# A hybrid decoder layer in float32 on eight cores: the order of the first two projection blocks, and the split of the early landing ring

## The chip, the cores and the metric

One Trainium2 chip, all 8 of its cores, one launch. The time is the device time of the slowest core in microseconds (us). No core talks to another: each computes 64 of the 256 output rows for one half of the output columns, so the eight programs are the same and differ only in their data.

## The reference

One layer, batch 1, 256 tokens, model width 2048, float32 throughout:

```python
h = rms_norm(x, norm1_g)
proj = einsum('bsd,de->bse', h, w_in)
# cb, cc, cx: short gated conv;  aq, ak, av: sliding-window attention;
# gq, gk, gv, gz, gb, ga: gated delta rule (the recurrence)
yc = rms_norm(cb * conv3(cc * cx))
ya = rms_norm(window_attention(rms_norm(aq), rms_norm(ak), av, sinks))
q, k, v = silu(conv4(concat(gq, gk, gv)))
yg = rms_norm(gated_delta_rule(q, k, v, gb, ga)) * silu(gz)
x = x + einsum(concat(yc, ya, yg), w_out)
h2 = rms_norm(x, norm2_g)
x = x + einsum(relu(einsum(h2, w_up))**2, w_down)
```

## The kernel before

**Weights as a stream.** All weights of the core's half pass once through SBUF in 328 chunks of 256 rows by 512 columns (512 KB). `LOADS` puts two chunks into one transfer from chunk 16 to six before the end (1 MB). SyncE issues the transfers in the order of the chunks (L451 to L465). Before each it waits until the fifth transfer before it has landed (`FLYING = 5`, the semaphores `raw_loaded`), and until TensorE is done with the chunk that lay in the slot (`chunk_done`, L451). The slots are laid out by `slots_of` (L59): `RING` of them (18 chunks) are free from the start; those of `LATE` (8) and `HI` (6) lie over tensors that the first stages use, and take chunks only once 72 chunks are done (`TAIL_END`); `SPARE` (4) come later still. From then on 32, later 36 chunks can lie in SBUF.

**The projection, blocks of 8 chunks.** `BLOCKS` gives the order in which TensorE goes through `w_in`: first `kv` (keys and values of the attention and the recurrence's two gate columns, 272 columns instead of 512, with weights of its own, `w_kv`), then `gk`, `gv`, `gq` (the recurrence's first keys, values, queries), then `aq` and eight more. The blocks `kv`, `gk` and `gv` are needed for all 256 tokens at a precision that TensorE reaches in three passes: each weight is split into a high half, made by ScalarE (`hi_of`, L587, into `w_hi`), and the rest, made by VectorE (`lo_of`, L858, in place), and a chunk is 12 matmuls (L1188 to L1190). `w_hi` has `HI` slots: the high half of the n-th split chunk waits until the chunk `HI` places before it is done (`hi_free`). ScalarE and VectorE do the split for chunk c + 3 at their step c (`AHEAD = 3`). The other blocks are needed for the core's own 64 tokens and a few before them, and take 4 or 8 matmuls a chunk.

**Each engine's queue is written out by chunk.** Every engine runs a loop over the chunk number c, and what belongs to a finished block stands in `side_work(c)` at fixed steps: ScalarE copies the block out of PSUM (`copy_block`), TensorE turns it (`turn_block`, at step `turn_block_at(b)`), ScalarE and VectorE take the four taps of the causal convolution (L710, L1017). After `kv` come the norm of the keys and the gates at the steps `A_KV` + 1, 2, 3 and on. A block's accumulators are one of two pairs of PSUM banks (`main[:, b % 2]`); block b may start when the pair of block b - 2 is free (`pair_free`). Four more banks are called `side`; the recurrence uses all of them later, from step 62 on.

**The root of the first norm.** The norm of x is applied after the product, as a factor `rstd` of each token, when a block is copied. ScalarE squares the four tiles of x at its steps 4, 5, 6, 7 (L597), GpSimd adds them up in three additions (L514, the first after two squares, the second after all four), TensorE sums over the partitions at its step `CPB + KV_LATE - 1` = 10 (L1321, 16 matmuls of one column, waits for `x_sq_added`), ScalarE makes the root at step 11 (L838) and then copies block 0.

**The recurrence** runs twice (four heads each) as side work at steps 62 to 126. It needs the gates as rows of a DRAM tensor: SyncE stores them behind the load of chunk 40 (`ROWS_OUT`, it waits for `gate_copied`) and fetches them behind that of chunk 44 (`ROWS_BACK`, it waits for `gate_stored`); ScalarE fetches the second half at step 86 (`ROWS_AT`).

```python
def hi_free(c):
    n = SPLIT.index(c)
    return SPLIT[n - HI] + 1 if n >= HI else 0
```

After the projection the kernel goes through `w_out` (chunks 104 to 135) and the MLP (136 to 327), with 4 matmuls a chunk.

## Time and profile before

| what | us |
|---|---|
| median of 3 runs | 577.26 (576.04 to 577.61) |
| the profiled execution, its own time | 578.37 |
| its span on the slowest core (core 6) | 576.6 |
| spans of the eight cores | 570.6 to 576.6 |
| TensorE busy | 471.9 (82%) |
| VectorE, ScalarE, GpSimd busy | 173.8, 144.7, 66.6 |
| weights and inputs moved | 175.71 MB, mean 305 GB/s |

The page cuts the span into 40 slices of 14.4 us; a digit is the busy share in tenths:

```profile
PE   2999998998999999788999999666666666666667
PEclk9999999999999999899999999999999989999999
DMA  7999779989846999999999999999999999999994
```

TensorE (PE) is full up to slice 25 and less full after it; the DMA engines are full from slice 14 on, and have holes before it.

### The profile page before, as it was taken

The numbers are of one execution on the slowest core, as the hardware profiler recorded it, in microseconds if no ns is written. First come the engines' busy times: TensorE is split into PE (matmuls) and PEld (weight loads), VectorE is DVE, ScalarE is ACT, GpSimd is POOL, SyncE is SP. The second block draws the span as 40 slices with busy tenths as digits, with TensorE's granted clock in tenths as the row PEclk, the third lists the DMA queues.
The fourth block names the chain that finished last, engine by engine and source line by source line (L and its number), as shares of the span: only waits on it lengthen the run. The fifth ranks groups of instructions, "written<-read, shape, count | busy, mean of one in ns | idle before, by whom it ended". The sixth has DMA issues, their size and how long they took to land.

```text
span 576.6 us, 7508 instructions; the slowest of 8 cores (570.6 to 576.6 us)
## 1 busy us (share of the span) xinstructions
PE 471.9 (82%) x3100; PEld 237.1 (41%) x3100; DVE 173.8 (30%) x302; ACT 144.7 (25%) x252; POOL 66.6 (12%) x90
## 2 busy tenths in 40 slices
PE   2999998998999999788999999666666666666667
PEld 2987844853685453254544333111211121122213
DVE  2886734435656750576413000000000000000000
ACT  4964317436912151502113111000000000000001
POOL 1198501000303100232000000000000000000000
PEclk9999999999999999899999999999999989999999
DMA  7999779989846999999999999999999999999994
GB/s 213 314 332 324 236 257 245 342 282 323 290 146 195 322 334 254 343 360 328 317 284 314 338 332 339 334 333 331 339 334 334 334 337 338 331 335 338 338 325 144
DMA packets 28178, 175.71 MB, mean 305 GB/s; under 512 B 3024, under 2 KB 5616, under 8 KB 8560
## 3 DMA queue, kind: packets, MB, share of 16 engines
q1 hardware_dynamic: 27424, 173.44, 91.0%
q10 hardware_dynamic: 720, 1.79, 1.7%
q8 instruction: 24, 0.39, 0.3%
q14 instruction: 10, 0.08, 0.1%
HBM read 174.94 MB, written 0.28 MB: 304 GB/s over the span
## 4 chain that ended last, share of the span: by engine, by line
DMA 53%; PE 32%; DVE 5%; ACT 5%; issue 2%; POOL 1%; SPq 1%; ACTq 0%; DVEq 0%
DMA landing<-in_weights 24%; DMA late_landing<-in_weights 10%; DMA hi_landing<-in_weights 8%; PE main L1195 8%; DMA spare_landing<-in_weights 5%; PE side L1213 5%; PE main L1188 4%; PE main L1190 4%; PE main L1189 4%; DMA buf<-gate_rows 3%; DMA landing<-in_w_kv 2%; PE main L1201 1%; POOL x_sb L514 1%; ACT w_hi L587 1%; DVE gdn_k L1017 1%
## 5 line engine op out<-in xcount | busy, mean ns | idle before, releaser
L900 DVE TENSOR_TENSOR mix<-q_sq 128x256 f32<-128x256 f32 x16 | 6.8, 426 | 246.2 <-ACT q_sq L781 246.2
L1188 PE MATMUL main<-w_hi,h_hi 128*128 128x512 f32 (+1 forms) x160 | 62.2, 389 | 13.4 <-DVE ring L856 11.0
L1195 PE MATMUL main<-landing,mix 128*64 128x512 f32 x248 | 61.1, 599 | 13.9 <-DMA landing<-in_weights 12.2
L1195 PE MATMUL side<-landing,h_own 128*64 128x512 f32 x216 | 52.1, 615 | 19.7 <-DMA landing<-in_weights 19.7
L1190 PE MATMUL main<-w_hi,h_lo 128*128 128x512 f32 (+1 forms) x160 | 60.2, 376 | 0.0
L1189 PE MATMUL main<-ring,h_hi 128*128 128x512 f32 (+1 forms) x160 | 60.1, 376 | 0.0
L788 ACT ACTIVATE tok<-side,rstd 128x512 f32<-128x512 f32 x16 | 11.0, 687 | 192.3 <-PE side L1195 192.3
L858 DVE TENSOR_TENSOR ring<-landing,w_hi 128x1024 fp32r<-128x1024 f32 x32 | 43.4, 1367 | 27.0 <-ACT w_hi L587 26.9
L1195 PE MATMUL main<-landing,h_own 128*64 128x512 f32 x200 | 49.5, 599 | 0.0
L1195 PE MATMUL side<-late_landing,h_own 128*64 128x512 f32 x120 | 28.6, 602 | 13.8 <-DMA late_landing<-in_weights 13.8
L1188 PEld LDWEIGHTS main<-w_hi,h_hi 128*128 128x128 f32 x160 | 31.2, 195 | 21.0 <-issue 12.2
L1195 PEld LDWEIGHTS side<-landing,h_own 128*64 128x64 f32 x216 | 14.9, 139 | 54.5 <-issue 34.7
L1190 PEld LDWEIGHTS main<-w_hi,h_lo 128*128 128x128 f32 x160 | 31.1, 194 | 5.3
L1189 PEld LDWEIGHTS main<-ring,h_hi 128*128 128x128 f32 x160 | 31.2, 195 | 4.5
L587 ACT ACTIVATE w_hi<-landing 128x1024 fp32r<-128x1024 f32 x32 | 32.9, 1052 | 0.8 <-DMA landing<-in_weights 0.6
L1195 PEld LDWEIGHTS main<-landing,mix 128*64 128x64 f32 x248 | 16.2, 136 | 37.7 <-issue 28.2
L1195 PE MATMUL side<-spare_landing,h_own 128*64 128x512 f32 x96 | 22.9, 601 | 9.2 <-DMA spare_landing<-in_weights 9.2
L1195 PE MATMUL side<-hi_landing,h_own 128*64 128x512 f32 x80 | 19.1, 601 | 11.4 <-DMA hi_landing<-in_weights 11.4
L803 ACT ACTIVATE buf<-side 128x512 f32<-128x512 f32 x12 | 7.2, 598 | 70.1 <-PE side L1213 46.1
L542 POOL TENSOR_TENSOR buf<-buf,joins 128x512 f32<-128x512 f32 x12 | 16.5, 1374 | 61.4 <-DVE buf L1108 32.6
L1195 PEld LDWEIGHTS side<-late_landing,h_own 128*64 128x64 f32 x120 | 7.5, 136 | 34.6 <-DMA late_landing<-in_weights 24.3
L1195 PE MATMUL main<-late_landing,mix 128*64 128x512 f32 x72 | 16.8, 596 | 5.8 <-DMA late_landing<-in_weights 5.8
(261 smaller groups left out, 551.3 us busy)
## 6 DMA issues: line engine op xcount, KB each, us to landing
landing<-in_weights SPq DMA_DIRECT2D x92, 1024.0 KB, 15.5
late_landing<-in_weights SPq DMA_DIRECT2D x28, 1024.0 KB, 15.6
hi_landing<-in_weights SPq DMA_DIRECT2D x21, 1024.0 KB, 15.9
spare_landing<-in_weights SPq DMA_DIRECT2D x12, 1024.0 KB, 15.7
landing<-in_weights SPq DMA_DIRECT2D x14, 512.0 KB, 8.2
landing<-in_w_kv SPq DMA_DIRECT2D x8, 272.0 KB, 8.6
buf<-in_x_t SPq DMA_DIRECT2D x4, 512.0 KB, 9.1
buf<-gate_rows SPq DMA_DIRECT2D x2, 512.0 KB, 10.4
```

Source lines behind the costliest of these rows:

```text
L514: pool.tensor_tensor(buf[to], buf[to], buf[other], ALU.add).then_inc(x_sq_added, 1)
L542: pool.tensor_tensor(tiles(part(l), CT), tiles(comb, CT), over(joins[:, l], CT), ALU.mult).then_inc(gdn_Al, 1)
L587: act.activation(high(c), raw(c), ACT.Copy).then_inc(hi_ready, 1)
L788: act.activation(tok[:, f % 2], side[:, 2 + f % 2], ACT.Copy, scale=rstd2[:, 0:1]).then_inc(hid_copied, 1)
L803: act.activation(y_sb, side[:, 0], ACT.Copy).then_inc(gdn_Ysb, 1)
L858: dve.tensor_tensor(low(c), raw(c), high(c).bitcast(F32), ALU.subtract).then_inc(lo_ready, 1)
L900: dve.tensor_tensor(hid[:, f % 2], relu, relu, ALU.mult).then_inc(hid_ready, 1)
L1188: pe.matmul(o, hi, w_h, start=k == 0, stop=False)
L1189: pe.matmul(o, hi, w_l, start=False, stop=False)
L1190: return pe.matmul(o, lo, w_h, start=False, stop=k == KT - 1)
L1195: return pe.matmul(tiles(bank, CT)[rows], left, raw(c)[:, j * CT:(j + 1) * CT], start=first, stop=last)
L1213: ins = pe.matmul(o[rows], left[:, rows], right, start=start, stop=stop)
```

## The change

1. The recurrence's first keys, `gk`, become block 0, and `kv` block 1. The 8 chunks of 272 columns are then chunks 8 to 15.
2. `kv` is accumulated, copied and turned in the banks `side[:, 0:2]`, not in a pair of `main`; block 0 uses pair 1, block 2 pair 0, and the wait on `pair_free` is counted without `kv`.
3. The root of the norm is wanted earlier against the chunks: `KV_LATE = 3` becomes `ROOT_LATE = 1`. TensorE sums the squares at its step 8 instead of 10, ScalarE makes the root and copies block 0 at step 9 instead of 11. The squares stay at ScalarE's steps 4 to 7.
4. The steps after `kv` move: `A_KV` is 17 instead of 12, so the gates are stored from step 26 instead of 21. `ROWS_OUT` and `ROWS_BACK` stay at 40 and 44.
5. `RING` is 20 instead of 18 and `HI` 4 instead of 6. Until 72 chunks are done, 20 chunks can lie in SBUF instead of 18; after that it is 32 and 36 as before. The high half of split chunk n now waits for split chunk n - 4.

The diff, without the places where only the name of a PSUM pair changes, and without the host's packing of the weights, which follows the new order:

```diff
 
-RING, LATE, HI, SPARE = 18, 8, 6, 4
+RING, LATE, HI, SPARE = 20, 8, 4, 4
 FIRST_PAIR, LAST_PAIRS = 16, 6
...
     gd_k, gd_v, gd_z = gd_q + gdn_w, gd_q + 2 * gdn_w, gd_q + 3 * gdn_w
-    return [("kv", at_k),
-            ("gk", gd_k), ("gv", gd_v), ("gq", gd_q),
+    return [("gk", gd_k),
+            ("kv", at_k),
+            ("gv", gd_v), ("gq", gd_q),
             ("aq", at_q),
...
     NBLK = len(BLOCKS)
-    AT_KV, AT_AQ, AT_Z, AT_CC, AT_CX, AT_CB = 0, 4, 6, 10, 11, 12
-    CONV_BLOCKS = [1, 2, 3, 5, 8, 9]
+    AT_KV, AT_AQ, AT_Z, AT_CC, AT_CX, AT_CB = 1, 4, 6, 10, 11, 12
+    CONV_BLOCKS = [0, 2, 3, 5, 8, 9]
+    PAIR = [1 if b == 0 else b % 2 for b in range(NBLK)]
     WHOLE = ("kv", "gk", "gv")
...
 
-    KV_LATE = 3
-    A_KV = CPB + 1 + KV_LATE
+    ROOT_LATE = 1
+    A_KV = CPB * (AT_KV + 1) + 1
     A_Q = CPB * (AT_AQ + 1)
...
 
-        def pair_ps(i):
-            return main[:, i % 2].rearrange("p m n -> p (m n)")
+        def pair_ps(b):
+            return main[:, PAIR[b]].rearrange("p m n -> p (m n)")
+
+        def of_kv(c):
+            return c // CPB == AT_KV
 
...
         def turn_block_at(b):
+            if b == 0:
+                return after(b) + ROOT_LATE + 2
             if b == AT_KV:
-                return after(b) + 3 + KV_LATE
+                return after(b) + 3
             return after(b) + (0 if BLOCKS[b][0] in ("gz", "cc", "cx", "cb") else 1)
...
             t = slots(c, 1)[:, 0]
-            if c < CPB:
+            if of_kv(c):
                 return t[:, :, 0:KVW + BA]
...
                     sp.wait_ge(att_o, 2)
-                if c < CPB:
-                    sp.dma_start(raw(c), w_kv[c].rearrange("p (j n) -> p j n", j=KPC)).then_inc(
+                if of_kv(c):
+                    sp.dma_start(raw(c), w_kv[c - CPB * AT_KV].rearrange("p (j n) -> p j n", j=KPC)).then_inc(
                         raw_loaded[u % FLYING], 16)
...
                     n, size = len(LOADS[u]), P * KPC * NB
-                    source = weights[(c - CPB) * size:(c - CPB + n) * size]
+                    first = c if c < CPB * AT_KV else c - CPB
+                    source = weights[first * size:(first + n) * size]
                     sp.dma_start(slots(c, n).rearrange("p u j n -> p (u j n)"), source.rearrange("(p x) -> p x", p=P)).then_inc(
...
                 for m in (1,) if kind in FOLDED else range(MT):
-                    ps, scale = main[:, b % 2, m], rstd[:, m:m + 1]
+                    ps, scale = main[:, PAIR[b], m], rstd[:, m:m + 1]
                     if b == AT_KV:
+                        ps = side[:, m]
                         keys = ps[:, 0:KV * DA].rearrange("p (k d) -> p k d", d=DA)
...
                 for b in range(NBLK):
-                    if c == after(b) + (KV_LATE if b == AT_KV else 0):
+                    if c == after(b) + (ROOT_LATE if b == 0 else 0):
                         copy_block(b)
 
-                if c == after(AT_KV) + KV_LATE:
+                if c == after(AT_KV):
                     act.wait_ge(blk_copied, AT_KV + 1)
...
                     square(c - CPB // 2)
-                if c == CPB + KV_LATE:
+                if c == CPB + ROOT_LATE:
                     act.wait_ge(ssum_ready, 1)
...
                                       ALU.mult).then_inc(att_scaled, 1)
-                if c == A_KV + 4:
-                    dve.wait_ge(att_qk, 1)
-                    dve.engine_nop().then_inc(pair_free, 1)
-
                 if c == A_KV + 8:
...
                 if c == A_KV + 1:
-                    dve.wait_ge(blk_copied, 1)
+                    dve.wait_ge(blk_copied, AT_KV + 1)
                     b_in = ba[:, :, 0:HG].rearrange("p m h -> p h m")
...
                 hi, lo = h_hi[:, k, m * P:(m + 1) * P], h_lo[:, k, m * P:(m + 1) * P]
-                if c < CPB:
+                if of_kv(c):
                     w_h, w_l = (w[:, j] for w in narrow(c))
-                    o = main[:, b % 2, m, 0:width(c)]
+                    o = side[:, m, 0:width(c)]
                 else:
                     w_h, w_l = (w[:, j * CT:(j + 1) * CT] for w in (high(c), low(c)))
-                    o = tiles(main[:, b % 2, m], CT)
+                    o = tiles(main[:, PAIR[b], m], CT)
                 pe.matmul(o, hi, w_h, start=k == 0, stop=False)
...
                 b, i = c // CPB, c % CPB
-                if i == 0 and b >= 2:
-                    pe.wait_ge(pair_free, b - 1)
+                if i == 0 and b > AT_KV + 1:
+                    pe.wait_ge(pair_free, b - 2)
                 if b == 0:
...
                         turn_block(b, c)
-                if c == CPB + KV_LATE - 1:
+                if c == CPB + ROOT_LATE - 1:
                     pe.wait_ge(x_sq_added, NCB - 1)
```

**ScalarE, from step 4 to the root.** What stands in a row: the line, the operation, what it writes and reads, and the semaphores that the row waits for. L585 and L587 (changed: L593 and L595) are the high halves, of 272 and of 512 columns, L597 (L605) the squares, L838 (L847) the root. Before:

```order
L585 ACTIVATE w_hi<-landing 128x2x272 [waits chunk_done,raw_loaded2]
L597 ACTIVATE x_sb<-buf 128x1024 [waits xt_loaded0]
L587 ACTIVATE w_hi<-landing 128x1024 [waits chunk_done,raw_loaded3]
L597 ACTIVATE x_sb<-buf 128x1024 [waits xt_loaded1]
L587 ACTIVATE w_hi<-landing 128x1024 [waits chunk_done,raw_loaded4]
L597 ACTIVATE x_sb<-buf 128x1024 [waits xt_loaded2]
L587 ACTIVATE w_hi<-landing 128x1024 [waits chunk_done,raw_loaded0]
L597 ACTIVATE x_sb<-buf 128x1024 [waits xt_loaded3]
L587 ACTIVATE w_hi<-landing 128x1024 [waits chunk_done,raw_loaded1]
L587 ACTIVATE w_hi<-landing 128x1024 [waits chunk_done,raw_loaded2]
L587 ACTIVATE w_hi<-landing 128x1024 [waits chunk_done,raw_loaded3]
L838 ACTIVATE rstd<-side,eps_col 128x2 [waits ssum_ready]
```

With the change:

```order
L595 ACTIVATE w_hi<-landing 128x1024 [waits chunk_done,raw_loaded2]
L605 ACTIVATE x_sb<-buf 128x1024 [waits xt_loaded0]
L593 ACTIVATE w_hi<-landing 128x2x272 [waits chunk_done,raw_loaded3]
L605 ACTIVATE x_sb<-buf 128x1024 [waits xt_loaded1]
L593 ACTIVATE w_hi<-landing 128x2x272 [waits chunk_done,raw_loaded4]
L605 ACTIVATE x_sb<-buf 128x1024 [waits xt_loaded2]
L593 ACTIVATE w_hi<-landing 128x2x272 [waits chunk_done,raw_loaded0]
L605 ACTIVATE x_sb<-buf 128x1024 [waits xt_loaded3]
L593 ACTIVATE w_hi<-landing 128x2x272 [waits chunk_done,raw_loaded1]
L847 ACTIVATE rstd<-side,eps_col 128x2 [waits ssum_ready]
```

The squares stand at the same steps, between the same chunks' high halves (chunks 7, 8, 9 and 10 ahead of the four squares), but `HI = 4` changes what these wait for: before, the high half of chunk 10 waited for 5 chunks to be done, now for 7, and those of chunks 7, 8 and 9 for 4, 5 and 6 instead of 2, 3 and 4. These chunks were narrow ones, and are now full ones up to chunk 7. Between the last square and the root there were three high halves, and there is one.

**TensorE, around the sum of the squares.** Three rows are one product in its three passes, and four such make a chunk. Before, the sum stands behind the third chunk of 512 columns (chunk 10):

```order
L1188 MATMUL main<-w_hi,h_hi 128x512
L1189 MATMUL main<-ring,h_hi 128x512
L1190 MATMUL main<-w_hi,h_lo 128x512
L1321 MATMUL side<-ones,x_sb 128x1 [waits const_step,x_sq_added]
L1321 MATMUL side<-ones,x_sb 128x1 x7
L1188 MATMUL main<-w_hi,h_hi 128x512 [waits lo_ready]
L1189 MATMUL main<-ring,h_hi 128x512
L1190 MATMUL main<-w_hi,h_lo 128x512
```

With the change it stands behind the first chunk of 272 columns (chunk 8):

```order
L1193 MATMUL side<-w_hi,h_hi 128x272
L1194 MATMUL side<-ring,h_hi 128x272
L1195 MATMUL side<-w_hi,h_lo 128x272
L1326 MATMUL side<-ones,x_sb 128x1 [waits const_step,x_sq_added]
L1326 MATMUL side<-ones,x_sb 128x1 x7
L1193 MATMUL side<-w_hi,h_hi 128x272 [waits lo_ready]
L1194 MATMUL side<-ring,h_hi 128x272
L1195 MATMUL side<-w_hi,h_lo 128x272
```

The sum moved two steps ahead, and the chunks around it are now short ones.

**VectorE, around the taps of the first keys.** L856 and L858 (changed: L865 and L867) are the low parts, L1017 (L1022) the taps. Before, the taps stand among low parts of `gv`, 512 columns wide:

```order
L1017 SCALAR_TENSOR_TENSOR gdn_k<-main,cols_sb,gdn_k 128x255 [waits conv_first]
L1017 SCALAR_TENSOR_TENSOR gdn_k<-main,cols_sb,gdn_k 128x255 x3
L858 TENSOR_TENSOR ring<-landing,w_hi 128x1024 [waits hi_ready]
L1017 SCALAR_TENSOR_TENSOR gdn_k<-main,cols_sb,gdn_k 128x254 [waits conv_step]
L1017 SCALAR_TENSOR_TENSOR gdn_k<-main,cols_sb,gdn_k 128x254 x3
L858 TENSOR_TENSOR ring<-landing,w_hi 128x1024 [waits hi_ready]
L925 COPY sink<-cols_sb 64x4
L926 COPY sink<-cols_sb 64x4
L1017 SCALAR_TENSOR_TENSOR gdn_k<-main,cols_sb,gdn_k 128x253 [waits conv_step]
L1017 SCALAR_TENSOR_TENSOR gdn_k<-main,cols_sb,gdn_k 128x253 x3
L1021 ISA [waits conv_step]
```

With the change they stand behind short chunks, and the low parts of `gv`'s first chunks stand between them:

```order
L865 TENSOR_TENSOR ring<-landing,w_hi 128x2x272 [waits hi_ready] x4
L1022 SCALAR_TENSOR_TENSOR gdn_k<-main,cols_sb,gdn_k 128x255 [waits conv_first]
L1022 SCALAR_TENSOR_TENSOR gdn_k<-main,cols_sb,gdn_k 128x255 x3
L865 TENSOR_TENSOR ring<-landing,w_hi 128x2x272 [waits hi_ready]
L1022 SCALAR_TENSOR_TENSOR gdn_k<-main,cols_sb,gdn_k 128x254 [waits conv_step]
L1022 SCALAR_TENSOR_TENSOR gdn_k<-main,cols_sb,gdn_k 128x254 x3
L867 TENSOR_TENSOR ring<-landing,w_hi 128x1024 [waits hi_ready]
L1022 SCALAR_TENSOR_TENSOR gdn_k<-main,cols_sb,gdn_k 128x253 [waits conv_step]
L1022 SCALAR_TENSOR_TENSOR gdn_k<-main,cols_sb,gdn_k 128x253 x3
L1026 ISA [waits conv_step]
L867 TENSOR_TENSOR ring<-landing,w_hi 128x1024 [waits hi_ready] x3
```

In both, one tap of four rows stands ahead of each low part; what changed is how long TensorE works meanwhile.

## Rows read from the trace of the kernel before

**Rows 1.** Windows of core 6: stretch and length; busy us (instructions) of TensorE, weight loads, VectorE, ScalarE, GpSimd; granted clock, DMA share, GB/s.
```profile
0.00:11.03 11.03, 0.00 (x0) 0.03 (x1) 1.68 (x4) 3.75 (x7) 2.60 (x16) 1.00 0.72 186
...
146.50:175.70 29.20, 28.23 (x150) 23.71 (x151) 18.76 (x19) 14.44 (x16) 7.94 (x4) 1.00 0.53 191
236.30:240.10 3.80, 0.01 (x2) 0.01 (x2) 2.81 (x4) 3.70 (x6) 0.25 (x1) 1.00 1.01 356
241.50:244.90 3.40, 3.40 (x11) 1.15 (x8) 0.22 (x1) 1.06 (x4) 0.00 (x0) 0.50 0.99 323
285.00:310.00 25.00, 24.63 (x232) 11.60 (x232) 6.09 (x12) 6.38 (x13) 0.00 (x0) 1.00 0.95 290
310.00:560.00 250.00, 177.58 (x982) 58.03 (x978) 9.18 (x18) 16.96 (x33) 0.00 (x0) 0.99 1.00 335
```
**Rows 2.** Chain of waits around 300 us: start, us, what.
```profile
296.96 3.46 PE main L1195 x16
...
300.48 11.47 DMA late_landing<-in_weights
```
**Rows 3.** Timeline of TensorE, matmuls of the narrow and the full chunks: start, us, instruction.
```profile
11.03 0.57 PE L1188 MATMUL main<-w_hi,h_hi 128*128 128x272 f32 x1 [11.03 <-DVE ring L856]
11.40 0.43 PE L1189 MATMUL main<-ring,h_hi 128*128 128x272 f32 x1
11.62 0.43 PE L1190 MATMUL main<-w_hi,h_lo 128*128 128x272 f32 x1
...
19.20 0.29 PE L1189 MATMUL main<-ring,h_hi 128*128 128x272 f32 x1
19.32 0.29 PE L1190 MATMUL main<-w_hi,h_lo 128*128 128x272 f32 x1
...
29.48 0.39 PE L1189 MATMUL main<-ring,h_hi 128*128 128x512 f32 x1
29.71 0.39 PE L1190 MATMUL main<-w_hi,h_lo 128*128 128x512 f32 x1
```
**Rows 4.** Timelines of ScalarE and VectorE: the split of a narrow and a full chunk.
```profile
9.47 0.66 ACT L585 ACTIVATE w_hi<-landing 128x544 fp32r<-128x544 f32 x1 [1.78 <-DMA landing<-in_w_kv]
...
23.43 1.06 ACT L587 ACTIVATE w_hi<-landing 128x1024 fp32r<-128x1024 f32 x1 [0.60 <-DMA landing<-in_weights]
...
10.16 0.73 DVE L856 TENSOR_TENSOR ring<-landing,w_hi 128x544 fp32r<-128x544 f32 x1 [1.48 <-ACT w_hi L585]
...
24.52 1.23 DVE L858 TENSOR_TENSOR ring<-landing,w_hi 128x1024 fp32r<-128x1024 f32 x1 [1.56 <-ACT w_hi L587]
```
**Rows 5.** TensorE's waits, 0 to 60 us: us in total, times, longest.
```profile
PE main L1188 <- DVE ring L858: 0.5, 2, 0.3
PE main L1188 <- DVEq L920: 0.3, 1, 0.3
```
**Rows 6.** Chain of waits, last square to the sum over the partitions.
```profile
28.19 1.04 ACT x_sb L597
29.30 3.20 POOL x_sb L514
32.56 2.40 POOL x_sb L514
35.01 1.95 PE side L1321 x16
```
**Rows 7.** Timelines of ScalarE and VectorE: the taps of the first keys.
```profile
58.14 1.57 ACT L710 ACTIVATE gdn_k<-main,cols_sb 128x256 f32<-128x256 f32 x4 [3.68 <-PE main L1300]
...
62.45 1.65 DVE L1017 SCALAR_TENSOR_TENSOR gdn_k<-main,cols_sb,gdn_k 128x254 f32<-128x254 f32 x4
```
**Rows 8.** The two fetches of the gate rows: DMA issues of the page (median us to landing).
```profile
buf<-gate_rows SPq DMA_DIRECT2D x2, 512.0 KB, 10.4
buf<-gate_rows ACTq DMA_DIRECT2D x2, 512.0 KB, 15.1
```
**Rows 9.** Chain of waits, the second fetch.
```profile
213.22 18.13 DMA buf<-gate_rows
```

More of the change, by code:

```diff
@@ L432, in width @@
         def width(c):
-            return KVW + BA if c < CPB else NB
+            return KVW + BA if of_kv(c) else NB
         block = ctx.enter_context(nc.Block())
@@ L643, in side_work @@
                     act.wait_ge(blk_turned, AT_KV + 1)
-                    act.activation(att_k[:], pair_ps(AT_KV)[:, 0:NB], ACT.Copy,
+                    act.activation(att_k[:], side[:, 0], ACT.Copy,
                                    scale=cols_b[:, KG:KG + 1]).then_inc(att_qk, 1)
@@ L1200, in halo @@
                 rows = slice(k % CT * HALO, (k % CT + 1) * HALO)
-                return pe.matmul(tiles(main[:, b % 2, 0], CT)[rows], h_own[:, k, 0:HALO], raw(c)[:, j * CT:(j + 1) * CT],
+                return pe.matmul(tiles(main[:, PAIR[b], 0], CT)[rows], h_own[:, k, 0:HALO], raw(c)[:, j * CT:(j + 1) * CT],
                                  start=k < CT, stop=k >= KT - CT)
@@ L1210, in product @@
                 if not beside(c):
-                    return pe.matmul(o, left, right, start=start, stop=stop)
+                    return pe.matmul(o, left[:, 0:P], right, start=start, stop=stop)
                 for rows in (slice(0, OWN), slice(OWN, P)):
@@ L1290, in turn_block @@
                     pe.wait_ge(blk_copied, b + 1)
-                ps = pair_ps(b % 2)
+                ps = side_ps(0) if b == AT_KV else pair_ps(b)
                 if b == AT_KV:
@@ L1380, in side_work @@
                     pe.wait_ge(cm_sq, 1)
-                    product(c, main[:, AT_CB % 2, 0, 0:OW], ones, own_sq[:]).then_inc(cm_sum, 1)
+                    product(c, main[:, PAIR[AT_CB], 0, 0:OW], ones, own_sq[:]).then_inc(cm_sum, 1)
                 for n in range(NCB):
@@ L1581 @@
         down = w_down[:, e * width:(e + 1) * width]
-        at = blocks[0][1]
+        at = next(col for kind, col in blocks if kind == "kv")
         gates = w_in.shape[1] - 2 * HG
         w_kv = chunks_of(np.concatenate([rows_in[:, at:at + 2 * KV * DA], rows_in[:, gates:]], axis=1))
-        parts = [chunks_of(rows_in[:, col:col + NB]) for _, col in blocks[1:]]
+        parts = [chunks_of(rows_in[:, col:col + NB]) for kind, col in blocks if kind != "kv"]
         for quad in QUADS:
@@ L1596 @@
         tiles = [t for part in parts for t in part]
-        first = w_kv.shape[0]
-        loads = [cs for cs in loads_of(first + len(tiles)) if cs[0] >= first]
-        weights = np.concatenate([np.concatenate([tiles[c - first] for c in cs], axis=1).reshape(-1) for cs in loads])
+        n_kv, at_kv = w_kv.shape[0], [kind for kind, _ in blocks].index("kv")
+        tiles[n_kv * at_kv:n_kv * at_kv] = [None] * n_kv
+        loads = [cs for cs in loads_of(len(tiles)) if tiles[cs[0]] is not None]
+        weights = np.concatenate([np.concatenate([tiles[c] for c in cs], axis=1).reshape(-1) for cs in loads])
         shared.append({"w_kv": np.ascontiguousarray(w_kv), "weights": weights,
```

30 lines of the change are left out of this document (15 added, 15 removed).

## The prediction

> **What bounds the kernel now.** I read the 40 slices first. TensorE is full to about 300 us; after it the DMA engines are. The windows make it exact: from 310 to 560 us the DMA share is 1.00 at 335 GB/s, while TensorE works 177.58 of 250 us; from 285 to 310 us it is the other way, 24.63 of 25 us and 0.95, and at 146.5 to 175.7 us the DMA engines stand half idle (0.53) [rows 1]. The chain of waits says the same: up to 300.4 us it runs through TensorE's chunks, then SyncE gets a slot, and from there one transfer stands behind the other to the end [rows 2]. The reader is to see that the stream of weights has holes before 300 us because the slots are full: it waits for TensorE, not TensorE for it. So two rules price everything here. A microsecond that TensorE loses before 300 us delays the release of every later slot, and the stream that follows, by a microsecond. A microsecond that the stream gains before 300 us is worth nothing, as the number of slots is 36 then, before and after the change.
>
> **The pace.** At full clock a narrow matmul follows the last after 0.125 us (19.20 to 19.32) and a full one after 0.227 us (29.48 to 29.71) [rows 3]: 12 make 1.5 us for a chunk of `kv`, 2.72 us for one of `gk`. The first matmuls follow at 0.227 us for 272 columns, half the pace, so TensorE starts at 1.2 GHz [rows 3].
>
> **The change, part by part** (against the profiled execution, which took 578.4 us; the median of the runs is 1.1 us lower).
>
> *The start, +1.65 us.* The first matmul waits for chunk 0: landing, high half, low part, 11.03 us [rows 3, 4]. Chunk 0 is now 240 KB larger. At the 335 GB/s of the full stream that is 0.7 us, at the 186 GB/s of the first 11 us 1.3 us [rows 1]; I take 0.75, since bytes come at the full rate once they come. The high half takes 1.06 instead of 0.66 us, the low part 1.23 instead of 0.73 [rows 4]: +0.9. TensorE starts at 12.7 us. The stretch at half clock costs the same either way. Chunk 0 then takes about 5.1 us (an estimate: 12 matmuls at 0.227 x 512/272), the next seven 2.72 each: 17.8 us, and 36.8 us for the end of block 0. The stream and the split keep up: a chunk needs 1.06 us of ScalarE and 1.23 of VectorE beside the pieces of h.
>
> *The sum of the squares, +3.0 us.* This is the largest term. Before, ScalarE was ahead: the last square started at 28.19 us, GpSimd's two last additions took 3.20 and 2.40 us and ended at 34.96, and TensorE, which came to the sum at the same time, waited next to nothing [rows 6]. Now the last square stands behind the high half of chunk 10, and that one, with four slots, waits for seven chunks. Seven are done at 34.1 us. The narrow high half takes 0.66 us, the square 1.04: 35.8. The two additions, 5.6 us: 41.4. TensorE comes to the sum after chunk 8, 1.5 us behind block 0's end, at 38.4 us. It waits 3.0 us, and nothing else of its own stands ahead. From below 2.2 us, if both additions take 2.40. By the Trainium skill, SBUF — State Buffer, section "SBUF: two separate sides", the port that VectorE and GpSimd share is a lock that whoever starts first holds for the whole instruction. By that rule the first of the two would not be lengthened here, as VectorE's low part of chunk 10 is over when it starts, and the sum below would be 0.8 us less. I keep the 5.6 us of the rows, because VectorE's copies of the identity matrix still follow at that moment, as before.
>
> *The clock after that wait, +1.7 us.* TensorE stood from 236.3 to 240.1 us (busy 0.01 us), did about a microsecond of tiny products, and from 241.5 to 244.9 us the granted clock was 0.50, 1.2 GHz [rows 1]. In the changed kernel it stands 3.0 us and then makes 16 matmuls of one column in 1.95 us [rows 6]. The sum itself without the wait did not lower the clock on this core. The changed stretch is like that one. I take one stretch of 3.4 us at half pace, 1.7 us lost; 0 and 3.4 are its ends.
>
> *The taps beside short chunks, +0.8 us.* Block 0 is turned after chunk 11, then come ScalarE's four rows (1.57 us) and three taps on VectorE (1.65 each) [rows 7], with a low part behind each: 0.72, 1.23, 1.23. Counted from the turning, the low part of chunk 16 is ready after 1.57 + 1.65 + 0.73 + 1.65 + 1.23 = 6.8 us, and TensorE has only four narrow chunks until it wants it, 6.0 us: 0.8 us late. Before, it had chunks of 2.72 us there. The low part of chunk 17 comes 2.9 us later, beside a chunk of 2.72: 0.2 at most, which I leave to the range (0 to 1.5).
>
> *Waits that go, -0.95 us.* TensorE's two waits for a low part at the passage from `kv` to `gk` (0.5 us) and that for the pair of banks of `kv` (0.3) [rows 5] have no reason any more; 0.15 stands for the small one at the sum.
>
> *The ring of 20, and the steps after `kv`: 0.* Every load up to chunk 88 may go one load (1 MB, 3.1 us) earlier. This ends with the holes around 150 to 175 us, and helps nobody, as TensorE never waited for a chunk there. The gates are stored from step 26, but the load of chunk 40 is issued when 22 chunks are done, so SyncE stands behind it for four steps, and once more behind the load of chunk 44 until the store is over; the loads of chunks 42 and 46 wait in line. When SyncE goes on, chunks 26 to 41 lie in SBUF: 14 of at least four matmuls (0.9 us at the pace above) and two full ones, some 18 us of work for TensorE, against a few us for a load in a stream that has holes. Chunk 46 has four full chunks more, 11 us. So it is hidden; if that cover were gone, SyncE's stand would be paid beyond those 18 us. The banks' exchange and `left[:, 0:P]` cost nothing: the same number of instructions, with the same columns.
>
> *Sum:* 1.65 + 3.0 + 1.7 + 0.8 - 0.95 = **+6.2 us**; 578.4 becomes 584.6, and the median, 577.3, becomes **583.5 us**. After step 24 I find nothing that swallows it: each later wait of TensorE hangs on a step of its own.
>
> **Rivals.**
> *The clock holds* (chance 0.13). Then 1.7 us fall away: 581.8 us. For it speaks that the sum's tiny matmuls did not lower the clock before; against it the 3.0 us of standing in front.
> *The fetch of the gate rows shortens, the other side* (0.09). The chain before 240 us runs through ScalarE's fetch, 18.13 us [rows 9]; the first fetch, on SyncE's queue with few loads in flight, took 10.4 us a transfer, this one 15.1 [rows 8]. If the ring of 20 has let the stream catch up by 213 us, so that no load is ahead of the fetch, it could come down to some 11.6 us, 6.5 us less: 577.0, no slower than before. It decides if the queue runs empty before the fetch. Against it: in the windows around the stand the DMA share is 1.01 [rows 1], and one load of lead is 3.1 us of a queue of five. By the Trainium skill, DMA: Bandwidth & Descriptors, section "Queues, rings and completion order", each DMA engine takes the rows it has work for in turn, packet by packet. By that rule the fetch shares with the loads however many stand in line, and takes 18 us again.
> *The stream sets the end from the beginning* (0.05). If its holes were what the end pays for, one load less of hole, 3.1 us, would come back: 574.2. Against it stands all of the first part: a hole is a wait for TensorE.
> *A second wait* (0.08). SyncE's long stand or the thinner cover of the high halves (four slots instead of six) reaches TensorE once more, or the clock stays down for a second stretch: 587 to 588.
> *The forecast* has the other 0.65.
>
> **Range and chances.** All terms at their lower ends (1.6 + 2.2 + 0 + 0 - 0.95) give 580.1 us, all at their upper ends (2.2 + 3.0 + 3.4 + 1.5 - 0.95) 586.4. To leave out no more than 2 in 10, with the sides of the other cases that lie near, I take **579.5 to 586.6**. About 0.3% (1.7 us) can be told from no change. Faster by more than that has 0.07 (the stream's case and a part of the fetch's), within it 0.08, slower 0.85.
>
> **What would show it.** Right: TensorE's first matmul near 12.7 us; a wait of 2 to 3 us for GpSimd at the sum (L1326), near 38 to 41 us, and the last square near 35 us instead of 28; a stretch at 0.50 behind it; 24 chunks done 4 to 7 us later than before; the stream full from about 306 us on, at the same rate. Wrong: no wait at L1326, since then ScalarE was ahead after all; a fetch of the gate rows well under 18 us; or TensorE's delay at step 24 there, and gone at 300 us.

## The result

| | median us | runs | ratio to before (95% interval) |
|---|---|---|---|
| before | 576.5 | 13 | |
| changed | 586.0 | 13 | 1.0135 (1.0102 to 1.0168) |
| forecast | 583.5 | 579.5 to 586.6 | |

The change makes the kernel 1.35% slower, 7.8 us by the ratio. The medians are of all 13 runs, while the ratio leaves out the runs of the chip's slow state (one before, five changed), and in five of the eight changed runs that it keeps, cores 6 and 7 had a mean granted clock of 0.93 to 0.94 and one of them was the slowest core. The three in which every core had 0.98 or more took 579.5 to 581.9 us, so a part of the 7.8 us belongs to the clock of these two cores and not to the order of work. In the profiled run of the changed kernel they were granted 0.81 of the clock for 161 us; what follows is therefore read on cores 0 to 5, whose spans are 576.2 to 578.7 us, unless all eight are named.

### The profile page after: what moved, and what is told of

The parts are those of the page before. It is cut to its first block, busy times and chain, and to the rows that moved or that the text cites. A ratio compares the mean times of both kernels' runs of the same rounds, so it can differ in the third digit from the quotient of the medians.

```text
span 593.5 us, 7507 instructions; the slowest of 8 cores (576.2 to 593.5 us)
## 1 busy us (share of the span) xinstructions
PE 500.1 (84%) x3100; PEld 256.1 (43%) x3100; DVE 170.6 (29%) x302; ACT 146.2 (25%) x252; POOL 64.4 (11%) x90
## 4 chain that ended last, share of the span: by engine, by line
DMA 53%; PE 38%; DVE 5%; ACT 3%; POOL 1%; issue 1%; ACTq 0%; SPq 0%; DVEq 0%
DMA landing<-in_weights 27%; PE main L1200 11%; DMA late_landing<-in_weights 9%; DMA spare_landing<-in_weights 5%; DMA hi_landing<-in_weights 5%; PE side L1218 5%; PE main L1193 4%; PE main L1194 4%; PE main L1195 4%; DMA buf<-gate_rows 3%; DMA landing<-in_w_kv 2%; PE main L1206 2%; PE main L1218 1%; POOL x_sb L522 1%; DVE buf L1066 1%; PE main L1305 1%
## 5 line engine op out<-in xcount | busy, mean ns | idle before, releaser
L1200 PE MATMUL side<-landing,h_own 128*64 128x512 f32 x256 | 61.0, 609 | 21.1 <-DMA landing<-in_weights 21.1
L1193 PE MATMUL main<-w_hi,h_hi 128*128 128x512 f32 x128 | 56.5, 441 | 12.2 <-DVE ring L867 12.2
L1200 PE MATMUL main<-landing,h_own 128*64 128x512 f32 x208 | 59.0, 675 | 0.0
L1194 PE MATMUL main<-ring,h_hi 128*128 128x512 f32 x128 | 54.8, 428 | 0.0
L1195 PE MATMUL main<-w_hi,h_lo 128*128 128x512 f32 x128 | 54.6, 426 | 0.0
L867 DVE TENSOR_TENSOR ring<-landing,w_hi 128x1024 fp32r<-128x1024 f32 x32 | 40.0, 1256 | 29.6 <-ACT w_hi L595 29.4
L595 ACT ACTIVATE w_hi<-landing 128x1024 fp32r<-128x1024 f32 x32 | 33.8, 1056 | 13.3 <-PE main L1195 8.8
L1193 PEld LDWEIGHTS main<-w_hi,h_hi 128*128 128x128 f32 x128 | 27.4, 214 | 19.8 <-issue 13.6
L1200 PEld LDWEIGHTS main<-landing,mix 128*64 128x64 f32 x256 | 17.0, 139 | 38.6 <-issue 28.2
L1200 PE MATMUL main<-late_landing,mix 128*64 128x512 f32 x112 | 26.3, 598 | 7.1 <-DMA late_landing<-in_weights 7.1
L1195 PEld LDWEIGHTS main<-w_hi,h_lo 128*128 128x128 f32 x128 | 27.4, 214 | 5.7
L1200 PE MATMUL side<-late_landing,h_own 128*64 128x512 f32 x80 | 19.1, 602 | 7.1 <-DMA late_landing<-in_weights 7.1
L1200 PEld LDWEIGHTS main<-landing,h_own 128*64 128x64 f32 x208 | 14.6, 149 | 18.3 <-issue 17.7
```

What stands on the lines that cost most here:

```text
L595: act.activation(high(c), raw(c), ACT.Copy).then_inc(hi_ready, 1)
L867: dve.tensor_tensor(low(c), raw(c), high(c).bitcast(F32), ALU.subtract).then_inc(lo_ready, 1)
L1193: pe.matmul(o, hi, w_h, start=k == 0, stop=False)
L1194: pe.matmul(o, hi, w_l, start=False, stop=False)
L1195: return pe.matmul(o, lo, w_h, start=False, stop=k == KT - 1)
L1200: return pe.matmul(tiles(bank, CT)[rows], left, raw(c)[:, j * CT:(j + 1) * CT], start=first, stop=last)
```

## The profile after

Windows of core 0 (the columns of [rows 1]): the start, the stretch behind the sum, the half empty stream, the old stand and what follows it, the two sides of the turn from TensorE to the stream.
```profile
0.00:10.91 10.91, 0.00 (x0) 0.03 (x1) 2.25 (x4) 4.24 (x7) 2.60 (x16) 1.00 0.85 229
40.70:47.50 6.80, 6.80 (x32) 6.80 (x32) 1.45 (x2) 2.93 (x6) 6.00 (x13) 0.50 0.99 342
151.90:181.10 29.20, 28.21 (x150) 23.44 (x148) 18.34 (x19) 14.61 (x16) 7.53 (x4) 1.00 0.56 196
242.40:246.20 3.80, 0.01 (x2) 0.01 (x2) 2.81 (x4) 3.71 (x6) 0.25 (x1) 0.91 0.97 332
245.50:252.30 6.80, 6.11 (x44) 3.27 (x45) 1.66 (x2) 1.70 (x6) 0.00 (x0) 0.50 0.58 199
290.00:315.00 25.00, 24.63 (x232) 11.84 (x230) 5.96 (x11) 5.37 (x11) 0.00 (x0) 1.00 0.96 291
315.00:560.00 245.00, 178.54 (x1006) 59.23 (x1004) 10.03 (x20) 17.97 (x35) 0.00 (x0) 0.99 1.00 340
```
The second row is new: 6.8 us at half clock, where the kernel before had none on this core. The turn to the stream looks as before, with TensorE busy for 24.63 of 25 us ahead of it and the DMA engines at 1.00 behind it. It comes at 307.8 us on this core, beside 300.4 us on core 6 before [rows 2].

Timeline of TensorE on core 0: the first matmuls, the sum, the first full chunk of block 2, the turning of block 11.
```profile
10.91 0.76 PE L1193 MATMUL main<-w_hi,h_hi 128*128 128x512 f32 x1 [10.91 <-DVE ring L867]
...
12.33 0.63 PE L1193 MATMUL main<-w_hi,h_hi 128*128 128x512 f32 x1
12.76 0.63 PE L1194 MATMUL main<-ring,h_hi 128*128 128x512 f32 x1
...
40.04 3.02 PE L1326 MATMUL side<-ones,x_sb 128*128 128x1 f32 x16 [2.85 <-POOL x_sb L522]
...
57.28 0.50 PE L1193 MATMUL main<-w_hi,h_hi 128*128 128x512 f32 x1 [0.67 <-DVE ring L867]
...
246.19 0.38 PE L1218 MATMUL main<-halo_fold,tok 128*64 128x3 f32 x4 [4.15 <-ACT tok L633]
```
Chain of waits on core 0: from the last square to the sum, the taps, the second fetch of the gate rows, the turn to the stream.
```profile
33.06 0.66 ACT w_hi L593
33.73 0.95 ACT x_sb L605
34.75 2.46 POOL x_sb L522
37.28 2.71 POOL x_sb L522
40.04 3.02 PE side L1326 x16
...
51.01 1.21 ACT gdn_k L719 x3
52.25 1.66 DVE gdn_k L1022 x4
53.90 0.63 DVE ring L865
54.53 1.56 DVE gdn_k L1022 x4
56.10 1.14 DVE ring L867
57.28 0.50 PE main L1193
...
218.87 18.59 DMA buf<-gate_rows
...
304.31 3.46 PE main L1200 x16
...
307.83 10.93 DMA late_landing<-in_weights
```
Beside [rows 6]: the last square starts at 33.6 us instead of 28.2 (the chain shows it from the end of the high half on, 33.73), GpSimd ends its second addition at 40.0 instead of 35.0, and TensorE, which was done with chunk 8 at 37.19, stands 2.85 us. All eight cores show 2.84 to 2.86. The 18.59 us of the fetch answer to the 18.13 of [rows 9].

How far TensorE is, from the moments at which its count of finished chunks rises (mean of the cores that are read, us after the start of the span):

| | first matmul | chunk 24 | chunk 104 | chunk 132 |
|---|---|---|---|---|
| before (8 cores) | 9.7 | 75.2 | 254.5 | 304.5 |
| changed (0 to 5) | 11.0 | 81.0 | 261.2 | 310.9 |
| difference | +1.3 | +5.8 | +6.8 | +6.4 |

So most of the loss is made before chunk 24 and is carried on, and another microsecond comes between chunks 24 and 104. The stream behind 300 us does not make it. The spans of these two profiles grow by less, 2.7 us (mean 577.4 us of cores 0 to 5, beside 574.7 of the eight before), and the rate of the full stream accounts for most of what is missing: from 320 to 560 us it was 340 or 341 GB/s on cores 0 to 5, and 335 to 338 before. That is 1% of some 250 us, 2.5 of the missing 3.7 us. The change did not make the stream faster: with the kernel before and 12 extra matmuls (below) it was 338 to 340 GB/s as well.

## The experiments

Two theories stood against each other. One: a late last square and an early sum meet on TensorE, and the stand that follows also lowers its clock. The other: the ring (its slots, its four places for high halves, the loads' order) makes the loss.

### Squares earlier

ScalarE's squares at steps 2 to 5 of the changed kernel.
```diff
-                if CPB // 2 <= c < CPB // 2 + NCB:
-                    square(c - CPB // 2)
+                if 2 <= c < 2 + NCB:
+                    square(c - 2)
```
Expected:

> The changed kernel, with ScalarE's squares of x at steps 2 to 5 instead of 4 to 7, so that the last square no longer stands behind the high halves that wait for block 0's seventh chunk. Theory (wait and clock at the sum of the squares are the main part of the loss): the last square starts near 27 us, TensorE waits at the sum for 0 to 0.5 us instead of 2.85, the granted clock does not fall there (or for one stretch less), chunk 24 is done 5 to 6 us earlier than in the changed kernel on cores 0 to 5 (about 75.5 us instead of 81.0), and the time comes near the kernel before, +0.5 to +2.5 us. Rival one (the tiny products lower the clock whether or not TensorE waited): the wait goes, the 6.8 us stretch at 0.50 stays, and chunk 24 comes 2.9 us earlier only. Rival two (something after step 24, ring or SyncE, makes the loss at the end): chunk 24 comes earlier, but the time stays within 0.3% of the changed kernel, +7 us to before.

Measured: 577.2 us beside 577.0 of before, ratio 1.0001 (0.9972 to 1.003). Timeline of core 0, last square and sum, and the window behind the sum:
```profile
29.25 1.04 ACT L605 ACTIVATE x_sb<-buf 128x1024 f32<-128x1024 f32 x1
...
37.80 1.84 PE L1326 MATMUL side<-ones,x_sb 128*128 128x1 f32 x16
...
40.40:47.20 6.80, 6.80 (x57) 6.80 (x57) 2.58 (x5) 4.92 (x11) 5.67 (x18) 1.00 0.98 328
```
The sum has no wait any more (no bracket behind its row), the clock there is 1.00 on all eight cores, and 57 matmuls run in 6.8 us behind the sum. The changed kernel ran 32 in its 6.8 us at half clock, the last of the tiny products among them. Chunk 24 is done at 74.4 us, 6.6 us earlier. These two lines undo the whole loss, and somewhat more than the +0.5 to +2.5 us expected. The last square came later than expected (29.3, not 27), without consequence.

### The sum later

The squares stay late; the sum and what hangs on it go two steps back.
```diff
-    ROOT_LATE = 1
+    ROOT_LATE = 3
```

> The changed kernel with the sum of the squares, rstd and everything that hangs on them in block 0 (its copy and turning) two steps later: the squares stay late, TensorE comes to the sum after chunk 10 instead of 8. Theory (it is the meeting of a late square and an early sum that costs, not the place of the squares alone): the wait at the sum falls from 2.85 us to 0 to 0.5, the granted clock stays at 1.00 or falls for 3.4 us on some cores only, chunk 24 is done 4 to 5.5 us earlier than in the changed kernel, time +0.5 to +3 us to before. Against it: block 0 is turned two steps later, so that the taps fall beside full chunks instead of narrow ones, or onto the low parts of block 2; a new wait of up to 1.5 us there would show. Rival (the slower stream after the change, not TensorE, makes the loss): time stays at +7 us.

Measured: 578.7 us beside 579.3, ratio 0.9994 (0.9978 to 1.001). Last square and sum on core 0:
```profile
33.35 1.05 ACT L605 ACTIVATE x_sb<-buf 128x1024 f32<-128x1024 f32 x1
...
39.82 1.95 PE L1326 MATMUL side<-ones,x_sb 128*128 128x1 f32 x16
```
The square is as late as in the changed kernel and costs nothing, since the sum comes after it, and the clock there is 1.00 on all eight cores. So it is the meeting that costs, not the place of the squares. Chunk 24 is done at 73.7 us, and TensorE's wait for the taps is gone too, where a new one was expected.

### The stand filled

Twelve full matmuls that nobody reads, in front of the wait: the delay stays, the standing goes.
```diff
                 if c == CPB + ROOT_LATE - 1:
+                    for _ in range(12):
+                        pe.matmul(tiles(side[:, 2], 2), h_hi[:, 0, 0:P], h_hi[:, 0:2], start=True, stop=True)
                     pe.wait_ge(x_sq_added, NCB - 1)
```


> The changed kernel with 12 matmuls of 512 columns, read by nobody, on TensorE right in front of the sum's wait for GpSimd: TensorE works 2.7 us where it stood 2.85, and comes to the sum no later than its data. It takes the standing away and leaves the delay. Theory (the standing lowers the clock, and that costs more than the 1.7 us of the prediction): the granted clock at 40 us stays at 1.00, or falls for 3.4 us where the kernel before shows it on some cores too; chunk 24 is done 2.5 to 3.5 us earlier than in the changed kernel (near 78 us instead of 81), and the time is 2.5 to 3.5 us less, +2 to +3 us to before. Rival (the 16 tiny products lower the clock by themselves): stretch of 6.8 us at 0.50 as in the changed kernel, same time as it.

Measured: 583.1 us beside 579.3, ratio 1.0073 (1.0052 to 1.0095). Chunk 24 is done 2.8 us earlier after the first matmul than in the changed kernel (67.2 us instead of 70.0). The clock holds on three cores and falls for 3.4 us on five. Windows of core 0, the fillers and the sum, and what follows it:
```profile
37.00:42.00 5.00, 4.84 (x28) 3.91 (x26) 1.32 (x1) 0.66 (x1) 4.92 (x3) 1.00 1.02 315
42.00:45.40 3.40, 3.40 (x29) 3.40 (x30) 0.00 (x0) 1.39 (x4) 2.99 (x6) 1.00 0.98 316
```
The same 16 tiny products follow here. With the stand in front of them the clock was at half for 6.8 us or more on every core; without it on none for more than 3.4. The stand and the clock behind it are thus told apart: the stand is 2.85 us, and the clock behind it cost about 3.5 us by the lengths of chunks 9 and 10 (worked out below). Chunk 24 came as expected, but the time did not: it is 4.2 us over before, where +2 to +3 was expected.

### The ring as before, in the new order

```diff
-RING, LATE, HI, SPARE = 20, 8, 4, 4
+RING, LATE, HI, SPARE = 18, 8, 6, 4
```

> The changed order of blocks with the ring as before: 18 landing slots and 6 places for high halves. ScalarE's high half of chunk 10 then waits for five chunks instead of seven. Theory (the four places set the last square, hence the wait): the last square starts 5.4 us earlier, near 28 to 29 us, where the narrow landing allows it; the wait at the sum is 0 to 0.5 us, and the time comes to +0.5 to +2.5 us, as with the early squares. Rival (it is landing, not the places, that holds chunk 10's high half back): the last square still starts near 33 us and nothing changes, +6 to +8 us.

Measured: 583.0 us beside 579.3, ratio 1.0059 (1.004 to 1.0079). Last square and sum on core 0:
```profile
30.72 1.05 ACT L605 ACTIVATE x_sb<-buf 128x1024 f32<-128x1024 f32 x1
...
37.32 1.95 PE L1326 MATMUL side<-ones,x_sb 128*128 128x1 f32 x16 [0.49 <-POOL x_sb L522]
```
The theory and the rival were both half right. The square comes 2.9 us earlier, not 5.4; the wait at the sum is 0 to 2.0 us instead of 2.85. But the clock still falls, for 3.4 us on three cores and 6.8 on four, and the time is 3.4 us over before, more than the +0.5 to +2.5 expected. Against the changed kernel this gives back 3.4 of the 6.6 us at chunk 24, and 4.4 of the 7.8 us in time: the four places make about half of the loss; the new order with its sum at step 8 makes the rest.

### The ring of 18, with the places' rule kept

Ring as in the last run, but the high halves go on to wait as with four places: the new ring's 20 slots are taken away alone.
```diff
-RING, LATE, HI, SPARE = 20, 8, 4, 4
+RING, LATE, HI, SPARE = 18, 8, 6, 4
...
-            return SPLIT[n - HI] + 1 if n >= HI else 0
+            return SPLIT[n - 4] + 1 if n >= 4 else 0
```


> The changed kernel with the ring of 18 landing slots and 6 places for high halves, of which the high halves go on to use the rule of four (the same work order as the changed kernel, without the ring of 20). Theory (the ring of 20 is worth nothing either way): chunk 24 at 81 us and chunk 132 at 311 us as in the changed kernel, time within 0.3% of it, +6 to +8 us to before. Rival (the ring of 20 keeps the stream ahead and is worth a load, or SyncE's stand behind the gates' store costs something): the time moves by 2 to 3 us to either side, and the transfers before 150 us end 3 us later than in the changed kernel.

Measured: 587.5 us beside 577.0, ratio 1.0135 (1.0085 to 1.0186); chunk 24 at 80.7 us, the wait 2.85 us. That the ratio is the changed kernel's to the last digit is chance: its interval is wide, and here too cores 6 and 7 had a mean clock of 0.93 to 0.94 in half of the runs that it keeps (0.81 for 161 us in the profiled one). The firm signs are the wait, the clock behind it (at half for 6.8 us on all eight cores) and chunk 24: they are those of the changed kernel, so no worth of the 20 slots shows.

### The ring of 20 alone, in the old order

```diff
-RING, LATE, HI, SPARE = 18, 8, 6, 4
+RING, LATE, HI, SPARE = 20, 8, 4, 4
```

> The kernel before with 20 landing slots and 4 places for high halves, and nothing else. Theory (size of the ring costs and gives nothing, the squares are the trouble only in the new order of blocks): within 0.3% of the kernel before; TensorE's chunk 24 at 75 us as before; the last square perhaps 1 to 2 us later, hidden by the later sum (step 10). Rival (four places for high halves are too thin by themselves): chunk 24 is 1 to 3 us later and the time 1 to 3 us longer. Other rival (20 slots let the stream catch up): 2 to 3 us faster.

Measured: 577.2 us beside 577.0, ratio 1.0007 (0.9975 to 1.0039). In the old order the four places harm nobody, as the sum comes at step 10, behind more work.

### A known delay

Twelve extra full matmuls on TensorE in the kernel before.
```diff
+                if c == 12:
+                    for _ in range(12):
+                        pe.matmul(tiles(side[:, 2], 2), h_hi[:, 0, 0:P], h_hi[:, 0:2], start=True, stop=True)
```

> The kernel before with 12 extra matmuls of 512 columns on TensorE at step 12, whose products nobody reads: a known delay of 2.7 us and nothing else. It prices the rule that a microsecond that TensorE loses before 300 us is a microsecond at the end. Theory (one for one): chunk 24 is done 2.7 us later, chunk 132 too, and the time is 2.7 us longer (+0.47%). Rival (the stream gives back a part after 300 us, as the changed kernel's cores 0 to 5 seem to do, where +6.1 us at chunk 132 is +3.2 us at the end): chunk 132 +2.7 us, time +1.0 to +1.6 us. Other rival (a wait before 300 us takes it up): chunk 132 less than +1 us.

Measured: 579.2 us beside 577.0, ratio 1.0051 (1.0025 to 1.0076), or 2.9 us; chunk 24 is 2.6 us and chunk 132 2.5 us later. One for one holds: over the timed runs the mean span of a core grows by 2.9 us too.

Side by side, with a last column that the low clock of cores 6 and 7 does not touch: the mean span of the cores that were granted over 0.96 of the clock, over the same timed runs, to that of the kernel before timed beside it (beside the changed kernel no such spans of before are on record):

| kernel | chunk 24 to before, us | chunk 104 | time, by the ratio | mean span |
|---|---|---|---|---|
| changed | +5.8 | +6.8 | +7.8 | |
| ring of 18, rule of four | +5.6 | +6.1 | +7.8 | +6.9 |
| stand filled | +3.5 | +4.1 | +4.2 | +3.5 |
| ring as before | +2.4 | +4.1 | +3.4 | +3.3 |
| 12 extra | +2.6 | +2.3 | +2.9 | +2.9 |
| squares earlier | -0.8 | -0.4 | +0.1 | 0.0 |
| sum later | -1.5 | -0.8 | -0.3 | -0.3 |

The mean spans follow the chunks. By the second row the order of work costs some 6.9 us, give or take 0.8; the other 0.9 us of that 7.8 can be the clock of cores 6 and 7.

### The other stand filled too

If standing lowers the clock, the old stand at 240 us (3.8 us, then 0.50 for 3.4 [rows 1]) is worth something. TensorE gets fillers in front of chunk 96, on half of its array. First 14 of them, on top of the early squares:
```diff
+                if c == CPB * AT_CB:
+                    for _ in range(7):
+                        for j in range(KPC):
+                            own_half(c, h_own[:, j, HALO:HALO + OWN], j, main[:, PAIR[b], 0], True, True)
```


> The changed kernel with the early squares, and 14 matmuls of 512 columns, read by nobody, on half of TensorE's array in front of chunk 96, where TensorE comes about 3 us too early to the turning of block 11 and stands 3.2 to 4.15 us for a copy of ScalarE, behind which the granted clock is 0.50 for 3.4 to 6.8 us. If standing is what lowers the clock, filling it gives back what no order of blocks touched: the stand falls under 1.2 us, the clock stays at 1.00 near 240 us, chunk 104 is done 1.5 to 3.5 us earlier counted from chunk 96's stand, and the time is 1.5 to 3.5 us less than with the early squares alone, that is 0.3 to 0.6% below the kernel before. Rival (the clock falls at that place whatever TensorE does, or the fillers take longer than the stand): same as with the early squares, or up to 1 us slower. Second rival (the stream, not TensorE, sets the end by then): clock stays up, time unchanged.

Measured: 578.5 us beside 579.3, ratio 0.9988 (0.9974 to 1.0001). Timeline of TensorE on core 0, the 14 fillers and the two matmuls of chunk 96 (a matmul of this kind has two records), and windows, the fillers and what follows:
```profile
234.43 7.09 PE L1200 MATMUL main<-late_landing,h_own 128*64 128x512 f32 x32
...
235.40:241.30 5.90, 5.90 (x30) 1.95 (x28) 3.89 (x4) 4.15 (x7) 0.73 (x1) 1.00 1.01 342
241.30:248.10 6.80, 6.80 (x88) 4.45 (x86) 3.31 (x9) 1.06 (x4) 0.00 (x0) 1.00 0.91 311
```
The clock holds at that place on all eight cores. But 16 matmuls in 7.0 us are 0.43 to 0.44 us each: 6.0 us of filler for a stand of 4. The clock's gain went into the fillers: from chunk 24 to chunk 104 TensorE took 179.4 us, beside 179.7 with the early squares alone, and the time, 0.7 us under before, missed the 1.5 to 3.5 us expected. With eight fillers (`range(4)`), on the early squares and on the late sum:

> The changed kernel with the early squares and 8 filler matmuls instead of 14 in front of chunk 96. In the run with 14 each took 0.43 us, 6.0 us in all, against a stand of 3.2 to 4.15: the clock held, but about 2 us of the gain went into fillers that ran past the stand. Eight take 3.4 us. Theory (standing lowers the clock, filling it holds it): a rest of the stand of 0 to 0.8 us, clock 1.00 near 240 us on most cores, chunk 104 done 1.5 to 2.5 us earlier than with 14, time 1.5 to 2.5 us less than with 14: 0.3 to 0.5% below the kernel before. Rival (the rest of the stand is enough to lower the clock): a fall of 3.4 us on most cores, and no gain. Second rival (the stream sets the end there): clock held, time the same as with 14.

> The changed kernel with the sum of the squares two steps later, and the same 8 filler matmuls in front of chunk 96. The late sum gave chunk 24 at 73.7 us, 0.7 us before the early squares, without the fillers. Theory: this is the best of the set, 0 to 0.7 us below the one with early squares and 8 fillers, 0.4 to 0.6% below the kernel before. Rivals as for that one.

The third is the kernel before with the same eight:

> The kernel before, nothing of the change, with the 8 filler matmuls in front of chunk 96. Theory (the gain belongs to the fillers alone, and is independent of the order of blocks): 1 to 2 us below the kernel before, as its clock falls for 3.4 us on six of eight cores, a loss of 1.7 us, and for 6.8 on two; clock 1.00 near 240 us. Rival (some of it comes with the new order): no difference to the kernel before. If the two new orders with fillers are within 0.1% of this one, nothing speaks for the change.

| eight fillers on | median us (before 574.8) | ratio | chunk 24 to chunk 104, us |
|---|---|---|---|
| changed, squares earlier | 575.1 | 1.0007 (0.9987 to 1.0026) | 178.0 |
| changed, sum later | 573.9 | 0.9983 (0.9963 to 1.0003) | 177.5 |
| before | 573.4 | 0.9974 (0.9957 to 0.9991) | 178.1 |

Windows of core 0 of the last one:
```profile
235.00:241.30 6.30, 6.25 (x58) 2.42 (x54) 3.94 (x5) 4.55 (x10) 0.35 (x1) 1.00 1.00 341
241.30:248.10 6.80, 6.80 (x76) 4.29 (x73) 5.19 (x13) 0.32 (x2) 0.00 (x0) 1.00 1.00 351
```
The clock near 240 us is not at half on any core of the three, but it did not hold as it did with 14 fillers: on cores 4 to 7 of all three it is 0.81 for 3.8 to 4.8 us, beginning between 237.9 and 241.5 us, and on cores 2 and 3 of the first and the last for 15.1 us. That misses the 1.00 expected on most cores. Core 0, shown, is one of those that kept it. No trace of the kernel without fillers was taken beside these three, on the same chip, so how its clock went there is not known, and no trace ties the gain in time to the clock. From chunk 24 to chunk 104 TensorE takes 178.1 us instead of 179.3 in the order of before, and 178.0 instead of 179.7 in the new one. Only in the old order is the time surely less, by 1.5 us (0.26%): it is the one version that beats both kernels. With the early squares the expected gain of 0.3 to 0.5% did not come in the time, although TensorE's gain to chunk 104 is there, and with the late sum the interval reaches 1, where 0.4 to 0.6% was expected. On the mean core the span is shorter than before's in all three, by 1.0, 2.0 and 1.5 us in the order of the table; why the slowest core of the first does not show it is left open. Nothing in the time speaks for the new order.

## Why the prediction was right, and where it was not

The direction, the place and the chain were right: a late square and an early sum, a wait at L1326 for GpSimd, the clock behind it, all before chunk 24, and nothing lost or won in the stream. Two terms were mis-sized, the clock's length and the waits that go, each by more than 1.6 us and in opposite directions. That the sum of +6.2 us lies so near the 5.8 measured at chunk 24 is luck: the two misses cancel. The sum is also 1.6 us under the 7.8 of the ratio. One microsecond of that is lost between chunks 24 and 104, where the sum had nothing, and a part is the clock of cores 6 and 7, of which it knew nothing.

- *The start, +1.65.* Measured +1.3 between the means of the cores. The term was worked out on core 6 alone, whose first matmul was the latest before (11.0 us, the others from 8.2 on). The stream brought 229 GB/s up to the first matmul on core 0 and 218 on core 6, where before it was 200 and 186 [rows 1]. Chunk 0 took 5.2 us against the 5.1 estimated.
- *The wait at the sum, +3.0.* Measured 2.85. By the prediction GpSimd's additions take 5.6 us; they took 2.46 and 2.71. The first was not lengthened as it had been before (3.20 us [rows 6]). That agrees with the rule quoted there from the Trainium skill, SBUF — State Buffer, section "SBUF: two separate sides". The prediction's reason to keep 5.6 us did not hold: VectorE's copies of the identity matrix did follow at that moment, up to 35.05 us, and the first addition beside them took 2.46 us. The wait of 2.2 us for two additions of 2.40 was too short as well, by 0.65 us: the additions were 0.37 us longer together, mostly the second, beside which VectorE's low part of chunk 11 took 1.31 instead of 0.73 us; the other 0.3 us are small gaps between the steps and a last square that ended 0.1 us later against TensorE than worked out. So a part of the 3.0 is near by chance.
- *The clock, +1.7: mis-sized.* I took one stretch of 3.4 us at half pace. It was 6.8 us on seven cores and 10.2 on core 2, at 0.50 from about 40 us on (from 37 on core 2). Chunks 9 and 10 took 11.2 us in the changed kernel and 4.8 with the early squares; less the wait of 2.85 that is 3.5 us lost, just above the upper end of 3.4. The length was copied from core 6 of before; two other cores of that very profile, 4 and 7, show 6.8 us at the same place, and the eight together give the wider price.
- *The taps, +0.8.* Measured 0.67, at chunk 16, as placed.
- *Waits that go, -0.95: mis-sized too.* The first ten chunks of before had more of them than the three I named. Chunks 2 to 9 took 16.3 us where six narrow and two full ones need 14.4, so 1.9 us, and two of eight cores had also a fall of 3.4 us after the sum, 0.4 on the mean. The four other measured terms make 8.4 us and chunk 24 is 5.8 later, so some 2.6 us were given back; 0.3 of them have no place. Reading three rows instead of comparing each chunk's length with its full pace was the mistake.
- *The ring and the steps after `kv`, 0.* The two runs on the ring confirm it for the 20 slots. The four places are a different matter: they stand in the prediction inside the wait's term, as the seven chunks that the last square waits for, and were its cause in about half.
- *One for one.* The 12 extra matmuls confirm it (2.7 put in, 2.9 out). Between chunk 24 and chunk 104 the changed kernel lost another microsecond, and the clock was at half for 6.8 us after the old stand on all six cores, where before it was for 3.4 on six of eight. No experiment aims at why.

Of the rivals, the held clock was false, and the fetch of the gate rows took 18.6 us again: a few microseconds of shift of the stream did not shorten it. That the fetch shares with the loads is the rule quoted there from DMA: Bandwidth & Descriptors of the Trainium skill; the trace agrees, with 18.59 beside 18.13 us. The last rival named two things. Its second wait showed on one core of six only, 1.1 us at L1300. Its other half, that the clock stays down for a second stretch, came true on all eight cores; it cost some 1.8 us more than the term, not the 3.5 to 4.5 us by which that case lies over the forecast.

## What to carry to other kernels

When a stage is moved to the front, look which of its small reductions comes with it, and who feeds that: here four squares of 1 us each, queued behind a buffer rule that had been harmless, made the loss. The stand of TensorE cost itself and the half clock behind it, here 2.85 and 3.5 us; shifting the join by two steps, or its producer, removed both. Filler matmuls removed most of the second part alone, and what they run longer than the stand is paid again, so they have to be measured in their own form. For a price copied from a trace, read the place on every core before its length is believed.

## What the runs showed of the hardware

- After nearly the same work TensorE's clock fell for 0, 3.4, 6.8 or 10.2 us. Behind the 16 tiny products it fell for 3.4 us on 2 of 8 cores before, which stood 0.14 us at most, and on none with the early squares or the late sum; with a stand of 2.85 us in front it fell for at least 6.8 on all, and with a stand of 0 to 2.0 us (the ring as before) for 3.4 on three, for 6.8 on four and not on one. The length does not follow the stand: there 1.98 us of standing was followed by 3.4 us at half, and 0.79 by 6.8; before, at the old stand, 4.15 by 3.4 and 3.98 by 6.8.
- The clock also went to 0.81, on two neighbouring cores at once: cores 6 and 7 for 161 us, from 50.5 us on in the changed kernel and from 256 us on with the ring of 18 and the rule of four, while no other core of those two profiles went there; with the eight fillers in pieces of 3 to 23 us, by pairs of cores again.
- Matmuls of 512 columns on one half of the array took 0.43 us each at full clock, nearly twice the 0.227 of a matmul of the split weights on the full array [rows 3]. Their operands are also plain float32, those of the split weights float32r (fp32r in [rows 4]), so the half array is not shown to be the reason.
- GpSimd's addition of 128 x 1024 took 2.40 to 3.20 us at different places of the same kernels, and a low part of VectorE that ran beside two of them took 1.31 us instead of 0.73.
